# Forty sums of weight quarters formed by GpSimd in place of VectorE, in a two-block transformer kernel

## The edit

The forty sums move from VectorE's instructions to GpSimd's. Their order and the places that they read and write stay. ScalarE's high parts of the sums, and the loads into places that a sum has read, now wait for GpSimd. GpSimd makes each sum once its quarters have landed, the low part of the place that it overwrites has been made, and its own instruction before is done. It makes 24 sums between the four copies and `second_terms`, and the other 16 behind `second_terms`.

```diff
@@ split_high (ScalarE)
-                on.wait_ge(*(landed(i) if i in landings else dve.of(("formed", i))))
+                on.wait_ge(*(landed(i) if i in landings else pool.of(("formed", i))))
@@ consume (VectorE)
                 e.tensor_tensor(LO[slot[i]][:, 0:n], raw_of(i), HI[slot[i]][:, 0:n].bitcast(f32), SUB).then_inc(*w_lo.mark(i))
-                for t in formed.get(i, ()):
-                    up_sum(t)
-
-            def up_sum(t):
-
-                z, j = chunks[t][0][2:], chunks[t][1]
-                a, b = {"T1": ("B11", "B12"), "T3": ("B12", "B22"), "T2": ("B22", "T1"), "T4": ("B21", "T2")}[z]
-                for q in (a, b):
-                    if q[0] == "B":
-                        on.wait_ge(*landed(place["up" + q, j]))
-                own()
-                tt(raw_of(t), raw_of(place["up" + a, j]), raw_of(place["up" + b, j]), ADD, ("formed", t))
@@ pool_program (GpSimd)
+            def up_sum(t):
+
+
+                z, j = chunks[t][0][2:], chunks[t][1]
+                a, b = {"T1": ("B11", "B12"), "T3": ("B12", "B22"), "T2": ("B22", "T1"), "T4": ("B21", "T2")}[z]
+                for q in (a, b):
+                    if q[0] == "B":
+                        on.wait_ge(*landed(place["up" + q, j]))
+                if z != "T3":
+                    on.wait_ge(*w_lo.of(place["up" + a, j]))
+                on.wait_ge(*pool.now())
+                e.tensor_tensor(raw_of(t), raw_of(place["up" + a, j]), raw_of(place["up" + b, j]), ADD).then_inc(*pool.mark(("formed", t)))
@@
             copies()
-            second_terms()
+            order = [t for k in range(len(ticks)) for i in done_at[k] for t in formed.get(i, ())]
+            for n, t in enumerate(order):
+                if n == 24:
+                    second_terms()
+                up_sum(t)
@@ load (SyncE, DMA issue)
                     if kind == "sum":
-                        on.wait_ge(*dve.of(("formed", prev)))
+                        on.wait_ge(*pool.of(("formed", prev)))
```

## What the kernel has to compute

```python
    for _ in range(DEPTH):
        ...
        h2 = _rmsnorm(x, norm2_w) * (1.0 + scale2) + shift2
        ffn = jnp.dot(jax.nn.silu(jnp.dot(h2, w_ffn_gate)) * jnp.dot(h2, w_ffn_up), w_ffn_down)
        x = x + gate2 * ffn
```

## The kernel as it stood

| | before |
|---|---|
| measured, median of 3 | 1520.65 us (1519.39 to 1521.84) |
| the profiled execution's own time | 1521.84 us |
| its span in the profile | 1520.0 us |
| TensorE (PE) busy | 1488.0 us, 98% |
| VectorE (DVE) busy | 1107.5 us, 73% |
| ScalarE (ACT) busy | 710.9 us, 47% |
| GpSimd (POOL) busy | 64.2 us, 4%, 93 instructions |
| chain that ended last | PE 85%, DVE 9%, ACT 2%, DMA 2% |
| low parts, VectorE, wl<-raw,wh | x248, 1208 ns each |
| sums raw<-raw, VectorE (24 of the forty) | x24, 1220 ns each |

### Profiler output for the unedited kernel

The page is one execution under the profiler, slowest core; times in us unless marked ns, Lnnn a source line. Parts: engine busy times, 40 slices in busy tenths (PEclk is TensorE's granted clock), DMA queues, the critical chain, the costliest instruction groups (busy, mean ns, idle before and its releaser), DMA issues.

```text
span 1520.0 us, 22717 instructions
## 1 busy us (share of the span) xinstructions
PE 1488.0 (98%) x9247; PEld 1248.8 (82%) x9247; DVE 1107.5 (73%) x1841; ACT 710.9 (47%) x1158; POOL 64.2 (4%) x93
## 2 busy tenths in 40 slices
PE   7999999999999999999999889999999999999999
PEld 5777888778877899999988777777788988888887
DVE  6669888875587698888789766787567456556885
ACT  4453334653221365455465553766525334434653
POOL 1000000000000011000000112200011000000000
PEclk9999999999999999999999989999999999999999
DMA  9423124358687678967357417850114232233473
GB/s 386 146 76 99 62 69 140 112 177 308 224 292 278 231 262 245 256 173 188 98 165 218 150 32 245 180 111 30 57 56 129 93 109 83 86 111 97 135 230 127
DMA packets 87025, 238.09 MB, mean 157 GB/s; under 512 B 12037, under 2 KB 12165, under 8 KB 85769
## 3 DMA queue, kind: packets, MB, share of 16 engines
q1 hardware_dynamic: 68312, 204.87, 39.5%
q0 software_dynamic: 18608, 31.77, 9.8%
HBM read 222.94 MB, written 45.35 MB: 177 GB/s over the span
## 4 chain that ended last, share of the span: by engine, by line
PE 85%; DVE 9%; ACT 2%; DMA 2%; issue 1%; POOL 0%; SPq 0%; DVEq 0%; ACTq 0%
PE bank L831 81%; PE bank L843 4%; DVE AR L2144 2%; DVE wl L2110 1%; DMA CST<-in_down 1%; DVE ACC L2107 1%; DVE Hl L2144 1%; ACT wh L1544 1%; DVE AR L2454 1%; DVE CST L2144 1%; DVE X L2144 0%; DVE G L2151 0%; DMA raw<-in_wst 0%; DMA X<-in_x 0%; DVE AR L2151 0%
## 5 line engine op out<-in xcount | busy, mean ns | idle before, releaser
L1544 ACT ACTIVATE wh<-raw 128x1024 fp32r<-128x1024 f32 (+1 forms) x248 | 259.0, 1046 | 335.4 <-PE bank L831 284.7
L2110 DVE TENSOR_TENSOR wl<-raw,wh 128x1024 fp32r<-128x1024 f32 (+1 forms) x248 | 297.2, 1208 | 96.9 <-ACT wh L1544 96.8
L831 PE MATMUL bank<-wh,Hh 128*128 128x512 f32 (+1 forms) x732 | 296.1, 405 | 1.5 <-DVE Hl L2144 0.7
L831 PE MATMUL bank<-wh,Hl 128*128 128x512 f32 (+1 forms) x732 | 283.9, 388 | 0.0
L831 PE MATMUL bank<-Hh,wh 128*128 128x256 f32 (+2 forms) x824 | 279.1, 339 | 4.6 <-DVE wl L2110 3.0
L831 PE MATMUL bank<-wl,Hh 128*128 128x512 f32 (+1 forms) x732 | 283.3, 387 | 0.0
L831 PE MATMUL bank<-Hl,wh 128*128 128x256 f32 (+2 forms) x824 | 277.1, 336 | 0.0
L831 PE MATMUL bank<-Hh,wl 128*128 128x256 f32 (+2 forms) x824 | 277.0, 336 | 0.0
L831 PEld LDWEIGHTS bank<-Hh,wh 128*128 128x128 f32 (+1 forms) x824 | 156.5, 190 | 22.4 <-DVE wl L2110 3.4
L831 PEld LDWEIGHTS bank<-Hl,wh 128*128 128x128 f32 (+1 forms) x824 | 156.5, 190 | 16.6 <-issue 0.5
L831 PEld LDWEIGHTS bank<-Hh,wl 128*128 128x128 f32 (+1 forms) x824 | 156.4, 190 | 16.5
(11 more groups left out here) (298 smaller groups left out, 2365.8 us busy)
## 6 DMA issues: line engine op xcount, KB each, us to landing
raw<-in_wst SPq DMA_DIRECT2D x212, 512.0 KB, 4.5
sums_dram<-in_down POOLq DMA_DIRECT2D x11, 2816.0 KB, 32.8
raw<-sums_dram SPq DMA_DIRECT2D x37, 512.0 KB, 4.1
raw<-in_down SPq DMA_DIRECT2D x25, 512.0 KB, 4.4
CST<-in_down SPq DMA_DIRECT2D x11, 1024.0 KB, 6.0
sums_dram<-CST SPq DMA_DIRECT2D x11, 1024.0 KB, 4.6
AR<-in_wst SPq DMA_DIRECT2D x8, 1024.0 KB, 10.5
CST<-in_wst SPq DMA_DIRECT2D x10, 512.0 KB, 6.5
```

The costliest lines, as they stand in the source:

```text
L831: return e.matmul(o, l, r, start=start, stop=stop, skip_group_check=True)
L1544: e.activation(HI[slot[i]][:, 0:width(i)], raw_of(i), ACT.Copy).then_inc(*w_hi.mark(i))
L2110: e.tensor_tensor(LO[slot[i]][:, 0:n], raw_of(i), HI[slot[i]][:, 0:n].bitcast(f32), SUB).then_inc(*w_lo.mark(i))
```

## Expected

TensorE was taken to bound the kernel where the change acts. The stall was put at 75 us (764 against 689), or 58 us with faster transfers; 1520.65 + 70 gave 1590 us, range 1550 to 1612.

## Timing with the edit

Slower: a run takes 4.6% more time than it did.

The kernel with the change takes 1589.53 us (median of 4, 1588.26 to 1590.46), beside 1520.02 us for the kernel before in the same runs: the ratio is 1.0457, with a 95% interval of 1.0441 to 1.0472. The time grew by 69.5 us. The profiled execution's span is 1588.7 us.

A forecast was written before the change was run, and what follows sets the result against it.

The forecast's parts named there:

- the mechanism forecast: GpSimd stands still at the fourth accumulating transfer; the 25th sum, queued behind it, comes late and TensorE stalls, 75 us lost.
- a stop of 75 us: TensorE's stall for the 25th sum (T1 of block 7): its use at 764 against 689, 75 us lost.
- The length of the standstill: In GpSimd's queue behind 24 sums: transfers start at about 677, an estimated 80 us until the fourth goes, at 759.
- The restart: TensorE goes on at 764: fourth transfer at 759, then about 5 us for sum, high and low part.
- 58 us, from 21 us for each transfer: Smaller loss at the same stall, if the accumulating transfers run faster alone, at 21 us each: 58 us.
- The 70 us of the final figure: Loss added to the 1520.65 us to give 1590 us; the stall was reckoned at 75 us, or 58 us.
- Even sums of 3 us would keep up: GpSimd's sums in the steady stage: seven products of 2.9 us pass while it makes four sums, so 3 us suffices.
- no room until most of the first three has been carried out: Reading of GpSimd's 82 us standstill before the change: the fourth accumulating transfer finds no room; expected again.

## Review

### Why the total came out right, and which of its steps did not

**The main cause.** GpSimd executes its instructions in order, and it stood still at its fourth accumulating transfer until the three ahead were nearly done. Before the change nothing urgent stood behind it; now the 25th of the forty sums does, and the whole chain of high part, low part and product behind that. With the change TensorE waited 62.6 us at one point for this; before, it ran through that stretch without a stop. With only the fourth transfer moved behind all the sums, the kernel took 1530.4 us in place of 1589.5 us: 59 of the 69.5 us lost are the standstill and what follows from it. That was the mechanism forecast, and the time of 1590 us was met. That it was met to within 1 us is luck. The prediction reckoned a stop of 75 us, used 70 and put everything else at nothing. Measured were a stop of 62.6 us and 6.5 us of other losses, and these errors cancelled.

**The length of the standstill was taken too large.** The prediction estimated 80 us from the first of the transfers to the issue of the fourth, from the 88 us of before, where the weight stream ran beside them. Measured were 746.17 - 677.42 = 68.75 us. The three landed 28.4, 47.2 and 66.2 us after their issue, against 32.8, 59.2 and 85.2 us before: with TensorE stopped, no weight load was issued between 686 and 758 us to share the DMA engines with. With only the fourth transfer moved, the weight loads ran on, and the same three landed 33.0, 58.2 and 82.2 us after their issue. (The profile gives medians of a stretch; the single landings follow from the medians of neighbouring stretches.) The restart was put at 764 and came at 754.06, so the stop was 62.6 us and not 75 us. The prediction also gave 58 us, from 21 us for each transfer; 21 us is what the first plain copy of this size took to land, and an accumulating one took 24.4 us and more with no other beside it. The 70 us of the final figure lie between the two, and no row says why there.

**The clock was left out.** After the stop of 62.6 us TensorE was granted 0.50 of its clock (1.2 in place of 2.4 GHz), and its first block product took 5.3 us in place of 2.9 us: 2.4 us.

**"Even sums of 3 us would keep up" held for the rate and not for the path.** The prediction said so of the sums on GpSimd and gave them no cost. They took 2.4 to 3.2 us each against 1.22 us on VectorE, and four in the time of seven products leave GpSimd idle time. But each sum is followed at once by its high and low part, and VectorE's low parts stretched from 1.22 to 1.94 us in the mean, so that moving 48.8 us of work off VectorE left it as busy as it was. With the transfers at about their old times and no standstill, the forty sums on GpSimd cost 10.7 us (1530.28 against 1519.53 us); with the transfers out of that stage altogether 4.8 us by the last sum. Why it is more with the transfers there was not separated. In the kernel as changed, the time from the last root (a small operation of GpSimd for a normalization) ahead of the stage to the last root behind the down projection is 968.3 - 543.9 = 424.4 us against 899.7 - 544.4 = 355.3 us, 69.1 us more. That is 62.6 us of stop, 2.5 us lost ahead of it (754.06 - 543.91 less 689.44 - 544.41 is 65.1 us up to the restart), 2.4 us of clock, and 1.6 us behind.

**Two operations that read the same memory side by side took turns.** A low part that began 0.27 us behind a sum ended 1.09 us behind the sum's end. The Trainium skill, "SBUF — State Buffer", section "Who interferes with whom", says that a VectorE instruction with two inputs in SBUF contends with a GpSimd instruction that reads SBUF, and that this is an exclusive lock, so that the other blocks fully. The trace agrees: 2.13 us of the sum were left when the low part began, and with its own 1.22 us that makes 3.35 us, where 3.22 us were measured. This bears on the 5 to 11 us that the sums cost, not on the standstill.

**What the standstill is stays open in part.** The prediction read it as no room until most of the first three has been carried out. The time of the fourth's issue fits: it began one to two us before the third landed, before and after the change. But it isn't a limit of three in flight. With plain copies in place of the four, all four went at once, and a later accumulating transfer stood still for 22.87 us behind a single one, until that one had landed (24.6 us after its issue). The kernel with the change and the one with plain copies had some 10,350 packets on the queue ahead of their first standstill; that this number sets it was not tried. With each of the four transfers split in two, GpSimd stood still again with 16544, 18608 and 22736 packets ahead.

### What to carry to other kernels

Before work is put on an engine that also issues DMA transfers, look for idle time marked "issue" ahead of its transfers: it costs nothing while the engine has nothing else to do, and nearly its whole length once something urgent stands behind it (here 62.9 us of idle GpSimd stopped TensorE for 62.6 us). Place a transfer that can stand still behind the urgent work, and look at which stage its bytes then fall in: here moving one of four left 10 us of the loss, moving all four to the next stage left 38 us. And don't take work that is moved off a busy engine as free: the sums moved to GpSimd held up the very VectorE operations that they were to make room for (low parts of 1.22 us took 1.94 us in the mean).

### What the runs showed that was not expected

- An accumulating transfer of GpSimd makes 2064 packets and a plain copy of the same size 1040. A transfer of about half the size makes the same 2064 packets, and takes the same 1.9 us to issue. With no other such transfer beside it, it landed after 24.3 to 28.4 us, about as long as a whole one (24.4 us). Cutting each of the four in two lengthened GpSimd's standstills from 62.9 to 94.1 us in all.
- The standstill moves with the transfers that were issued earlier: with four copies in place of accumulating ones there was none at the four, and one of 22.87 us appeared ahead of 976 us, where there had been none.
- The down projection, with a DMA share of 0.71 at 800 to 840 us before, had no room for more transfers: with all four behind the sums its share went to 1.07 and TensorE fell to 31.97 us of work in 40 us.
